# A decoder layer on one core: the down projection as seven block products, and indexer queries of 392 columns

## The chip, the core and the metric

The kernel runs on 1 core of one Trainium2 chip. The metric is the device time of one execution in microseconds (us); less is better. TensorE is called PE here (PEld is its weight load), VectorE DVE, ScalarE ACT, GpSimd POOL and SyncE SP.

## What is computed

One layer of a decoder for 512 prompt positions and 8 sample positions, model width 2048, everything in float32. The part that the change touches:

```python
def merge_and_ffn(h, attn_o, pool_o, ga, gb, b_gate, w_attn_out, w_pool_out, w_out, norm_ffn_g, w_up, w_down):
    ...
    h = h + jnp.einsum('btd,de->bte', merged, w_out)
    z = rms_norm(h, norm_ffn_g)
    a = jnp.square(jax.nn.relu(jnp.einsum('btd,df->btf', z, w_up)))
    return h + jnp.einsum('btf,fd->btd', a, w_down)

def indexer_scores(qi, wi, ki):
    s = jnp.einsum('bthi,bsi->bths', qi.astype(jnp.float32), ki.astype(jnp.float32)) * (IDX_DIM ** -0.5)
    return jnp.einsum('bths,bth->bts', jax.nn.relu(s), wi.astype(jnp.float32))
```

`w_up` is 2048 x 8192 and `w_down` 8192 x 2048. A query of the prompt attends to the 128 keys with the highest indexer scores among those at or before it, so the first 128 positions need no scores: they keep every key they see. A final RMS norm follows.

## The kernel before, in words

Activations lie transposed: features on the 128 partitions, the 520 positions (512 + 8) along the free axis as two halves f of 260 columns (256 of the prompt, 4 samples). To keep float32 accuracy each operand is split into a high and a low part (`hi`, `lo` of a weight, `fh`, `fl` of an activation), and each product of a 128x128 weight tile is three matmuls: high x high, high x low, low x high. Each matmul of the big projections has 260 columns.

Weights come as 2 MB loads on SP's queue into `raw` (two slots). ACT writes the high half (line 722, `split_high`), POOL subtracts it from the raw weights for the low half (line 1090, `split_low`), and PE multiplies (line 1801, `unit`). One load gives two units.

The stages: input projection with indexer, attention and pooling beside it; merge; output projection (the residual h goes to memory, `residual_scratch`); up projection; down projection; final norm. The up projection works in 32 sets of 256 output features, each by seven products of blocks (the Strassen-Winograd scheme) in place of eight: DVE forms the sums of weight blocks and all low halves there (lines 1612 to 1636), and the results go to memory (`ffn_scratch`).

The down projection runs in 8 groups of 1024 rows of `w_down` (`group`). For the group ahead, DVE applies relu and square (line 1720) and the factor `rvar`, the inverse variance of the norm (1723), ACT writes `fh` (1039), and DVE `fl` (1727). Each group has 8 units of 256 output features; a unit is 8 x 2 x 2 x 3 = 96 matmuls. DVE adds each PSUM result to `h` (line 1753), which was loaded with the residual at the start. There are 64 units. The last products are followed by transposes of `h` by PE (`y_turn`), the norm and the stores.

In the indexer stage eight units, one for each pair of query heads, compute the queries for all 520 columns; ACT copies the high halves (line 764), DVE subtracts the low ones (line 1362), and six score steps of the pair before are interleaved with each unit (line 1811).

The order on every engine is the order of the program. Engines wait on semaphores by count; each waits in order, so what stands behind a waiting instruction waits too.

Of the kernel before, what the change touches and what calls it, by code (L numbers as in the profile page):

```python
# [24 lines left out]
F32 = mybir.dt.float32  # L25
# [7 lines left out]
P = 128  # L33
# [46 lines left out]
DN_PAIRS = D // 512  # L80
DN_UNITS = 2 * DN_PAIRS
# [5 lines left out]
SUMS = {SEVENTH: 1, SIXTH: 2, FIFTH: 3, FOURTH: 4}  # L87

# [3 lines left out]
def program(nc, x_prompt, x_sample, cache_k, cache_v, cache_kidx, state_pool, page_table, norm_mix_g, w_in,  # L92
# [44 lines left out]
    craw = at("craw", [P, NJ, 2, HC], F32, R1 + 2 * Z)  # L137
    fh = [at("fh0", [P, NJ, 2, HC], F32R, R1 + 3 * Z), at("fh1", [P, NJ, 2, HC], F32R, R1)]
    fl = [at("fl0", [P, NJ, 2, HC], F32R, R1 + 4 * Z), at("fl1", [P, NJ, 2, HC], F32R, R1 + Z)]
    h = at("h", [P, KD, 2, HC], F32, R1 + 5 * Z)  # L140
    yrow = at("yrow", [P, 4, D], F32, R1 + 33280)
    ysam = at("ysam", [NB, D], F32, ZS)
    hS = at("hS", [P, KD, NB], F32, R1 + 66048)
# [6 lines left out]
    gfin = at("gfin", [P, D], F32, R2)  # L150
    ysq = at("ysq", [P, D], F32, R2 + 8192)
# [263 lines left out]
    s_rsq = sem("ffn_squared")  # L415
    s_rq = sem("ffn_scaled")
    s_fh = sem("ffn_high")
    s_fl = sem("ffn_low")
# [43 lines left out]

    def raw_unit(kind, u):
        return (wide if kind == "wide" else tall)(u % 2)((u // 2) % 2)
# [28 lines left out]

    TOP_PER = TOPK_S // 8 // QKV_IT

# [48 lines left out]
    def _(sp):  # L544
# [123 lines left out]
        up_store(UP_SETS - 1, 3)
        for s in range(2):
            sp.wait_ge(s_fst[s], 16 * (UP_SETS // 2))  # L670

        def down_loads(g, first=False, last=False):
            for k in range(DN_PAIRS):
                if not (first and k < 2):
                    sp.wait_ge(lo_done, g * DN_UNITS + 2 * (N_E + k) - 2)
                    down_load(g, k)
                if k == 1 and not last:
                    sp.wait_ge(s_fl, g * NJ + NJ)
                    ffn_in(g + 1)
# [20 lines left out]


    def landed(n):

        par = n % 2
        c = sum(2 if N_C <= m < N_C + C_PAIRS else 1 for m in range(par, n + 1, 2))
        return 16 * c
# [3 lines left out]
    def _(act):  # L710
# [51 lines left out]
        def queries_high(j):  # L762
            act.wait_ge(pe_halves, 2 * (2 * N_QI + j + 1))
            act.activation(qih[:, j, :].rearrange("p (f c) -> p f c", f=2), PP[:, j % 2, :, 0:HP], ACT.Copy)\
                .then_inc(s_qih, 1)
# [264 lines left out]
        with act.Fori(1, UP_LOOPS - 1) as it:  # L1030
            for i in range(28):
                up_slot(it, i)
        for i in range(24):
            up_slot(UP_LOOPS - 1, i)

        def ffn_split(g, par, c):
            act.wait_ge(s_rq, g * NJ + (c + 1))
            hold()
            act.activation(fh[par][:, c, :, :], craw[:, c, :, :], ACT.Copy).then_inc(s_fh, 1)

        act.wait_ge(up_done, UP_PRODUCTS - 4)
        for c in range(3):
            ffn_split(0, 0, c)
        act.wait_ge(up_done, UP_PRODUCTS - 2)
        split_high(2 * N_E, "tall")
        for c in range(3, NJ):
            ffn_split(0, 0, c)
        act.wait_ge(up_done, UP_PRODUCTS)

        def group(it, g2):  # L1050

            g = it * 2 + g2
            static = isinstance(it, int)
            for c in range(DN_UNITS):
                v = g2 * DN_UNITS + c + 1
                if static:
                    if not (g == E_GROUPS - 1 and c == DN_UNITS - 1):
                        split_high(2 * N_E + 2 * DN_UNITS * it + v, "tall")
# [1175 lines left out]
```

## Time and profile before

| | |
|---|---|
| time, median of 3 runs | 2960.77 us (2959.76 to 2961.19) |
| profiled execution | 2962.44 us, of which the span from first to last instruction 2960.7 us |
| PE busy | 2882.1 us, 97%, 23119 matmuls |
| PE weight loads busy | 2805.9 us, 95% |
| DVE, ACT, POOL busy | 1420.0 us (48%), 863.8 us (29%), 859.7 us (29%) |
| mean granted clock of PE | 0.993 |
| HBM | read 310.55 MB, written 41.19 MB |

The page of the profile gives busy times by engine, the span in 40 slices, the chain of work that ended last, the costliest groups of instructions (by line, engine and tiles, out<-in) and the DMA issues. The trace can be asked for the same by stretch (windows), for single instructions in order (timeline), and for all instructions of a line. "Idle before ... <-X" names what ended the engine's idle time. Consecutive matmuls overlap in these records, so what a matmul costs is read from the distance of their starts.

### The profile page before, as it was taken

Reading aid. Unit: us, or ns where it says so; the run is one execution under the profiler, and the core shown is the slowest. Engines: PE = TensorE matmul, PEld = TensorE weight load, DVE = VectorE, ACT = ScalarE, POOL = GpSimd, SP = SyncE. Lnnn points to the kernel's source line nnn. Section 1 sums busy time; section 2 is a strip of 40 time slices with the busy share of each in tenths; the row PEclk is TensorE's granted clock in tenths of the full one; section 3 lists DMA queues with packets and bytes.
Section 4 is the critical chain, followed back from the end, with each engine's and each line's share of the span. In section 5 each row is a group of like instructions: output and inputs, shape, how many; then the busy total and the mean of one; then the engine's idle time right before and its main releaser. Section 6 shows DMA issues by size and latency. Waiting matters only on the chain.

```text
span 2960.7 us, 53780 instructions
## 1 busy us (share of the span) xinstructions
PE 2882.1 (97%) x23119; PEld 2805.9 (95%) x23119; DVE 1420.0 (48%) x2186; ACT 863.8 (29%) x1055; POOL 859.7 (29%) x280
## 2 busy tenths in 40 slices
PE   6999999999999999999989999999999999999997
PEld 6998999999999979999989999999989999999997
DVE  4544765637455503331157777777762222322212
ACT  4123222222222214223343344444432222222212
POOL 3332332323225533333310000000024444444431
PEclk9999999999999999999999999999999999999999
DMA  5321332312225653334424434434463333333321
GB/s 185 107 72 58 123 100 76 96 63 81 93 76 200 221 176 108 129 122 129 130 86 135 136 121 138 136 122 136 136 223 110 108 126 115 115 115 109 120 100 59
DMA packets 268737, 354.80 MB, mean 120 GB/s; under 512 B 9706, under 2 KB 199346, under 8 KB 267225
## 3 DMA queue, kind: packets, MB, share of 16 engines
q1 hardware_dynamic: 232067, 296.01, 30.2%
q10 hardware_dynamic: 29262, 30.28, 3.1%
q0 software_dynamic: 7200, 25.30, 2.4%
q8 instruction: 183, 3.00, 0.4%
q14 instruction: 25, 0.20, 0.0%
HBM read 310.55 MB, written 41.19 MB: 119 GB/s over the span
## 4 chain that ended last, share of the span: by engine, by line
PE 85%; issue 5%; DVE 4%; POOL 2%; ACT 1%; DMA 1%; DVEq 1%; ACTq 0%; POOLq 0%; SPq 0%
PE PP L1801 57%; PE PP L2153 18%; PE AB L2153 3%; PE AB L1811 3%; POOL lo L1090 2%; PE AB L1986 1%; PE AB L2044 1%; DMA qb<-q_scratch 1%; PE AB L1979 1%; PE AB L1871 0%; DVE prod L1513 0%; DVE craw L1720 0%; ACT AB L743 0%; DVE scS L1448 0%; DVE lo L1612 0%
## 5 line engine op out<-in xcount | busy, mean ns | idle before, releaser
L1090 POOL TENSOR_TENSOR lo<-raw,hi 128x2048 fp32r<-128x2048 f32 x168 | 798.9, 4756 | 1966.5 <-ACT hi L722 1285.2
L722 ACT ACTIVATE hi<-raw 128x2048 fp32r<-128x2048 f32 x168 | 321.2, 1912 | 628.3 <-PE PP L1801 610.0
L1801 PE MATMUL PP<-zh,hi 128*128 128x260 f32 x2336 | 499.2, 295 | 2.0 <-DVE dheld L1302 1.1
L1801 PE MATMUL PP<-zh,lo 128*128 128x260 f32 x2336 | 471.0, 283 | 0.0
L1801 PE MATMUL PP<-zl,hi 128*128 128x260 f32 x2336 | 470.7, 283 | 0.0
L1801 PE MATMUL PP<-fh,hi 128*128 128x260 f32 x2048 | 413.9, 283 | 7.0 <-issue 5.0
L1801 PE MATMUL PP<-fh,lo 128*128 128x260 f32 x2048 | 413.5, 284 | 0.0
L1801 PE MATMUL PP<-fl,hi 128*128 128x260 f32 x2048 | 412.7, 283 | 0.0
L1801 PEld LDWEIGHTS PP<-zh,hi 128*128 128x128 f32 x2336 | 360.2, 189 | 29.9 <-issue 23.2
L1801 PEld LDWEIGHTS PP<-zh,lo 128*128 128x128 f32 x2336 | 361.1, 189 | 0.0
L1801 PEld LDWEIGHTS PP<-zl,hi 128*128 128x128 f32 x2336 | 360.9, 189 | 0.0
L1612 DVE TENSOR_TENSOR lo<-raw,hi 128x1024 fp32r<-128x1024 f32 x224 | 274.4, 1225 | 159.0 <-ACT hi L981 159.0
L1753 DVE TENSOR_TENSOR h<-PP,h 128x520 f32<-128x520 f32 x128 | 89.5, 700 | 500.6 <-PE PP L1801 500.6
L1801 PEld LDWEIGHTS PP<-fh,hi 128*128 128x128 f32 x2048 | 316.6, 189 | 7.7 <-issue 6.3
L981 ACT ACTIVATE hi<-raw 128x1024 fp32r<-128x1024 f32 x224 | 237.2, 1060 | 279.6 <-DVE raw L1629 75.6
L1801 PEld LDWEIGHTS PP<-fh,lo 128*128 128x128 f32 x2048 | 316.5, 189 | 0.0
L1801 PEld LDWEIGHTS PP<-fl,hi 128*128 128x128 f32 x2048 | 315.6, 189 | 0.0
L733 ACT COPY held<-eps 1x1 f32<-1x1 f32 x113 | 21.3, 188 | 370.8 <-PE PP L1801 255.2
L1801 PE MATMUL PP<-mgh,hi 128*128 128x260 f32 x512 | 104.7, 286 | 0.0
L1801 PE MATMUL PP<-mgh,lo 128*128 128x260 f32 x512 | 103.1, 283 | 0.0
L1801 PE MATMUL PP<-mgl,hi 128*128 128x260 f32 x512 | 103.1, 283 | 0.0
L2153 PE MATMUL PP<-a,hi 128*128 128x260 f32 x512 | 95.9, 287 | 5.8 <-DVE stg L1682 5.8
(381 smaller groups left out, 5199.9 us busy)
## 6 DMA issues: line engine op xcount, KB each, us to landing
raw<-in_w_in_dram SPq DMA_DIRECT2D x36, 2048.0 KB, 8.4
raw<-in_w_up_dram SPq DMA_DIRECT2D x32, 2048.0 KB, 9.0
raw<-in_w_down_dram SPq DMA_DIRECT2D x32, 2048.0 KB, 8.0
ffn_scratch<-stg SPq DMA_DIRECT2D x32, 520.0 KB, 2.8
craw<-ffn_scratch SPq DMA_DIRECT2D x16, 1040.0 KB, 6.3
raw<-in_w_out_dram SPq DMA_DIRECT2D x8, 2048.0 KB, 9.7
gates_scratch<-gst ACTq DMA_DIRECT2D x32, 260.0 KB, 3.4
raw<-in_w_attn_out_dram SPq DMA_DIRECT2D x8, 1024.0 KB, 5.4
```

The source lines that it names most:

```text
L722: act.activation(part(hi, kind, u), raw_unit(kind, u), ACT.Copy).then_inc(hi_done, 1)
L733: ins = act.copy(held[0:1, holds % 16:holds % 16 + 1], eps[0:1, :])
L981: act.activation(ring_hi[i % 4], up_weights(s, pos), ACT.Copy).then_inc(up_hi, 1)
L1090: pool.tensor_tensor(part(lo, kind, u), raw_unit(kind, u), part(hi, kind, u).bitcast(F32), ALU.subtract)\
L1612: dve.tensor_tensor(ring_lo[i % 4], up_weights(s, pos), ring_hi[i % 4].bitcast(F32), ALU.subtract)\
L1753: dve.tensor_tensor(hm, PP[:, e, :, 0:HC], hm, ALU.add).then_inc(drained[e], 1)
L1801: mm = pe.matmul(PP[:, slot, f, 0:HC], w[:, k, P * e:P * e + P], a[:, f, :], start=(k == 0 and n == 0), stop=(k == nk - 1 and n == 2))
L1811: mm = pe.matmul(out, sta(stas[a]), mov(movs[b]), start=(n == 0), stop=(n == 2))
L1979: mm = pe.transpose(AB[:, 2, P * t:P * t + P], pr[:, x % 2, P * t:P * t + P], ident[:, :])
L1986: mm = pe.matmul(AB[:, 3, 0:HD], pT[:, x % 2, P * t:P * t + P], vn[:, jj, t, HD * hh:HD * hh + HD], start=(t == 0), stop=(t == i))
L2044: mm = pe.matmul(AB[:, 2 + c, :], pz[:, f, b, :], kv[:, (2 * b + f) % 4, 512 * c:512 * c + 512], start=(b == 0 and f == 0), stop=False)
L2153: mm = pe.matmul(out, w[:, k, :], a, start=(k == 0 and n == 0 and not onto), stop=(k == KH - 1 and n == 2), skip_group_check=onto or opens)
```

## The change

The down projection now works in 64 sets `S` (8 groups of 1024 rows, each with 8 sets of 256 output features). A set is one 1 MB load of `w_down` into one of three buffers `dnraw`, cut into four blocks of 4 x 128 rows by 128 columns, and seven products of 4 x 3 = 12 matmuls of 260 columns (`dn_product`). The activations of a group are four blocks A11, A12, A21, A22 (4 tiles of 128 rows by half of the positions) from which the operands A11, S2, A12, S3, S1, A22, S4 are made once for all 8 sets of a group:

- ACT: relu and square of each block, the high parts of the seven operands (each 128x1040), the high halves of all seven weight operands of a set (`dn_split`, 128x512) and a copy of the first product (`p1d`).
- DVE: the block sums S1 to S4 of the activations in two halves, the four weight sums T1 to T4 (`weights_sum`), the low halves of weight operands 0 to 3, and six accumulations of PSUM into `h` a set (`accumulate`; plain copies in the first group).
- POOL: the low parts of the seven operands, the low halves of weight operands 4 to 6, and the addition of the first product to three quarters of a set's results (`add_p1`, 128x780).

The factor `rvar` and the residual are applied at the end, set by set in the last group (`scale`, `add_residual`, `finish`); the residual goes to `hres` for that. The operands of group 0 are prepared within the last loop of the up projection.

The indexer's query units leave out the first 128 prompt positions: one matmul of 392 columns per weight tile and term in place of two of 260 (`index_unit`).

Cut to its core, engine by engine. The products, their banks and the columns:

```diff
+DN_OPERANDS = ("A11", "S2", "A12", "S3", "S1", "A22", "S4")
+    DN_A, DN_B, DN_D = BANK_A, BANK_B, BANK_C
+    DN_OUT = (DN_A, DN_B, DN_A, DN_D, DN_B, DN_D, DN_B)
+    H21_B, H11_A, H22_D, H22_B, H21_D, H12_B = range(1, 7)
...
+    QI_COLS = slice(P, 2 * HC)
+    QI_N = 2 * HC - P
```

ACT:

```diff
+        for S in range(DN_ALL):
+            g, s = divmod(S, DN_SETS)
+            for p in range(7):
+                act.wait_ge(up_done, dn_done(S, p))
+                if p == 0:
+                    if S >= 2:
+                        act.wait_ge(s_p1a, S - 1)
+                    act.activation(p1d[:, S % 2], DN_A, ACT.Copy).then_inc(s_p1c, 1)
+                if S < DN_ALL - 1:
+                    dn_split(S + 1, p)
+                if g < E_GROUPS - 1 and (s, p) in prepare:
+                    step, name = prepare[(s, p)]
+                    step(g + 1, name)
```

POOL:

```diff
+        prepare = {3: "A11", 4: "A12", 5: "S3", 6: "S1", 7: "S2"}
+        for S in range(DN_ALL):
+            g, s = divmod(S, DN_SETS)
+            if s == 0 and g:
+                operand(g, "A22")
+                operand(g, "S4")
+            elif s in prepare and g < E_GROUPS - 1:
+                operand(g + 1, prepare[s])
+            elif g == E_GROUPS - 1 and s >= 2:
+                add_residual(s - 2)
+            if S:
+                add_p1(S - 1)
+            if S < DN_ALL - 1:
+                for p in range(4, 7):
+                    dn_split(S + 1, p)
```

DVE:

```diff
+        prepare = {2: "S3", 3: "S1", 5: "S2", 6: "S4"}
...
+            for p in range(7):
+                if p:
+                    accumulate(S, p)
+                if not last:
+                    if p == 0:
+                        weights_sum(S + 1, T3)
+                    elif p < 5:
+                        dn_split(S + 1, p - 1)
+                    if p == 1:
+                        weights_sum(S + 1, T2)
+                    elif p == 4:
+                        weights_sum(S + 1, T1)
+                    elif p == 5:
+                        weights_sum(S + 1, T4)
+                if chunk and p in (0, 6):
+                    operand_sum(g + 1, chunk, slice(0, 2) if p == 0 else slice(2, 4))
```

PE:

```diff
+        def index_unit(u, hooks):
+                for n, (w, a) in enumerate(((h_w, mh), (h_w, ml), (l_w, mh))):
+                    mm = pe.matmul(PP[:, u % 2, 0, 0:QI_N], w[:, k, :], a, start=(k == 0 and n == 0),
+                                   stop=(k == KD - 1 and n == 2))
...
+            pe.wait_ge(*dn_low(S, p))
+            if p == 0:
+                pe.wait_ge(*((up_out, dn_out(S - 1, H11_A)) if S else (s_c11, UP_SETS)))
+            elif p == 1:
+                pe.wait_ge(up_out, dn_out(S - 1, H12_B) if S else 5 * UP_SETS - 5 + U2_OUT)
+            elif p == 2:
+                pe.wait_ge(s_p1c, UP_SETS + S + 1)
+            elif p == 3:
+                pe.wait_ge(up_out, dn_out(S - 1, H21_D) if S else 5 * UP_SETS - 5 + U4_OUT)
+            else:
+                pe.wait_ge(up_out, dn_out(S, {4: H21_B, 5: H22_D, 6: H22_B}[p]))
```

`dn_low(S, p)` is the count that the low half of weight operand p reaches, on DVE's semaphore for p under 4 and on POOL's for the others; `dn_out(S, x)` is that of accumulation x on DVE.

DVE in the down projection. Before, the work of one unit and the group ahead (`craw` the activations, `fl` their low part, `PP` PSUM):

```order
L1720 SCALAR_TENSOR_TENSOR craw<-craw 128x520
L1723 TENSOR_TENSOR craw<-craw,rvar 128x520
L1753 TENSOR_TENSOR h<-PP,h 128x520 x2
L1727 TENSOR_TENSOR fl_81<-craw,fh_79 128x520
L1720 SCALAR_TENSOR_TENSOR craw<-craw 128x520
```

Now, from the sum T3 of one set to its sum T4 (`dnraw` the weights, `dnh` and `dnl` their high and low halves):

```order
L1908 TENSOR_TENSOR dnraw_105<-dnraw_105 128x4x128
L1985 TENSOR_TENSOR h<-PP,h 128x260
L1901 TENSOR_TENSOR dnl_115<-dnraw_105,dnh_108 128x512
L1912 TENSOR_TENSOR dnraw_105<-dnraw_105 128x4x128
L1985 TENSOR_TENSOR h<-PP,h 128x260
L1901 TENSOR_TENSOR dnl_116<-dnraw_105,dnh_109 128x512
L1985 TENSOR_TENSOR h<-PP,h 128x260
L1901 TENSOR_TENSOR dnl_117<-dnraw_105,dnh_110 128x512
L1985 TENSOR_TENSOR h<-PP,h 128x260
L1901 TENSOR_TENSOR dnl_118<-dnraw_105,dnh_111 128x512
L1916 TENSOR_TENSOR dnraw_105<-dnraw_105 128x4x128
L1985 TENSOR_TENSOR h<-PP,h 128x260
```

Five operations a unit, three of them with two SBUF inputs, became fourteen a set, eight of them with two SBUF inputs, and the accumulations now stand between the splits.

POOL in the down projection. Before, one subtraction a unit:

```order
L1090 TENSOR_TENSOR lo<-raw,hi 128x2048
L1089 REGISTER_ALU
L1090 TENSOR_TENSOR lo<-raw,hi 128x2048
L1244 REGISTER_ALU
L1244 COMPARE_AND_BRANCH
```

Now, two sets (`dl` an operand's low part, `p1d` the copy of the first product):

```order
L1388 TENSOR_TENSOR dl_93<-craw_122,dh_81 128x1040
L1400 TENSOR_TENSOR h<-h,p1d 128x780
L1393 TENSOR_TENSOR dnl_119<-dnraw_107,dnh_112 128x512
L1393 TENSOR_TENSOR dnl_120<-dnraw_107,dnh_113 128x512
L1393 TENSOR_TENSOR dnl_121<-dnraw_107,dnh_114 128x512
L1388 TENSOR_TENSOR dl_97<-craw_123,dh_85 128x1040
L1400 TENSOR_TENSOR h<-h,p1d 128x780
```

The one long operation became four shorter ones and, in most sets, an operand's low part; all of them read two SBUF tiles.

## Rows read from the trace of the kernel before

**Rows 1.** The page: the chain by line, and one of the DMA issues (KB, us to landing).
```profile
PE PP L1801 57%; PE PP L2153 18%; PE AB L2153 3%; PE AB L1811 3%; POOL lo L1090 2%; PE AB L1986 1%; PE AB L2044 1%; DMA qb<-q_scratch 1%; PE AB L1979 1%; PE AB L1871 0%; DVE prod L1513 0%; DVE craw L1720 0%; ACT AB L743 0%; DVE scS L1448 0%; DVE lo L1612 0%
...
raw<-in_w_down_dram SPq DMA_DIRECT2D x32, 2048.0 KB, 8.0
```

**Rows 2.** Windows (us; busy us of PE, PEld, DVE, ACT, POOL; clock; DMA).
```profile
172.00:310.00 138.00, 137.87 (x920) 118.08 (x919) 52.49 (x72) 41.55 (x65) 37.18 (x9) 1.00 0.22 69
...
2185.00:2190.00 5.00, 0.24 (x1) 0.27 (x2) 5.00 (x3) 0.34 (x1) 4.50 (x1) 0.72 1.05 393
2190.00:2195.00 5.00, 5.00 (x27) 5.00 (x28) 4.90 (x9) 1.72 (x6) 0.00 (x0) 0.59 1.05 394
2195.00:2200.00 5.00, 4.02 (x32) 3.65 (x31) 2.94 (x5) 3.00 (x4) 0.69 (x1) 1.00 0.30 71
...
2206.00:2850.00 644.00, 644.00 (x5361) 644.00 (x5362) 184.22 (x278) 147.47 (x166) 283.05 (x56) 1.00 0.32 112
```

**Rows 3.** Timeline of one down unit (start, us, engine, line, operation).
```profile
2506.10 1.92 ACT L722 ACTIVATE hi<-raw 128x2048 fp32r<-128x2048 f32 x1 [8.12 <-PE PP L1801]
...
2508.05 0.70 DVE L1723 TENSOR_TENSOR craw<-craw,rvar 128x520 f32<-128x520 f32 x1
...
2508.10 5.13 POOL L1090 TENSOR_TENSOR lo<-raw,hi 128x2048 fp32r<-128x2048 f32 x1 [6.40 <-ACT hi L722]
...
2511.87 0.70 DVE L1753 TENSOR_TENSOR h<-PP,h 128x520 f32<-128x520 f32 x1 [3.12 <-PE PP L1801]
...
2517.63 1.92 ACT L722 ACTIVATE hi<-raw 128x2048 fp32r<-128x2048 f32 x1 [8.12 <-PE PP L1801]
```

**Rows 4.** The chain in order of time (start, us, what).
```profile
1598.22 17.25 PE PP L2153 x144
1615.47 2.87 PE AB L2153 x24
...
2925.73 8.65 PE PP L1801 x72
```

**Rows 5.** Timeline of PE in the indexer stage.
```profile
213.88 0.33 PE L1811 MATMUL AB<-kih,qil 64*128 64x384 f32 x1
214.06 0.33 PE L1811 MATMUL AB<-kil,qih 64*128 64x384 f32 x1
```

**Rows 6.** Timeline, all engines, where the down projection starts.
```profile
2185.01 4.50 POOL L1090 TENSOR_TENSOR lo<-raw,hi 128x2048 fp32r<-128x2048 f32 x1 [681.32 <-PE PP L2153]
2185.32 4.75 DVE L1720 SCALAR_TENSOR_TENSOR craw<-craw 128x520 f32<-128x520 f32 x1
...
2190.10 0.70 DVE L1723 TENSOR_TENSOR craw<-craw,rvar 128x520 f32<-128x520 f32 x1
...
2190.72 0.69 DVE L1727 TENSOR_TENSOR fl<-craw,fh 128x520 fp32r<-128x520 f32 x1
```

**Rows 7.** Instructions by line (DVE; ns min/median/max), lines 1345 and 1572.
```profile
L1345 DVE TENSOR_TENSOR ub<-ub x20: 685/693/4978, 68.5 to 166.2; 128x512 f32<-128x512 f32 x20
...
L1572 DVE TENSOR_TENSOR mgl<-gab,mgh x8: 686/2158/3964, 1159.0 to 1305.8; 128x520 f32 x8
```

**Rows 8.** Groups by form (busy us, mean ns; idle before).
```profile
L1039 ACT ACTIVATE fh<-craw 128x520 fp32r<-128x520 f32 x64 | 40.5, 633 | 0.0
...
L1676 DVE TENSOR_TENSOR u<-PP,p1c 128x260 f32<-128x260 f32 x32 | 13.6, 426 | 2.9
...
L890 ACT ACTIVATE gab<-gab 128x1040 f32<-128x1040 f32 x8 | 8.6, 1072 | 30.7 <-DVE mgl L1572 22.4 <-DMA gab<-gates_scratch 8.3
...
L1118 POOL TENSOR_TENSOR lo<-raw,hi 128x1024 fp32r<-128x1024 f32 x1 | 2.4, 2354 | 17.2 <-ACT hi L753 17.2
```

**Rows 9.** Timeline of PE from the up to the down projection.
```profile
2184.49 0.28 PE L2153 MATMUL PP<-a,lo 128*128 128x260 f32 x1
2189.76 0.77 PE L1801 MATMUL PP<-fh,hi 128*128 128x260 f32 x2 [4.98 <-issue]
```

More of the change, by code:

```diff
@@ L79 @@
 E_GROUPS = FF // FFG
-DN_PAIRS = D // 512
-DN_UNITS = 2 * DN_PAIRS
+DN_SETS = D // 256
+DN_ALL = E_GROUPS * DN_SETS
 KH = KD // 2
@@ L461, in tall, with landed @@
         return lambda slot: raw[:, slot, :].rearrange("p (k c) -> p k c", k=8)[:, :, 256 * u_half:256 * u_half + 256]
+    def landed(n):
+        par = n % 2
+        c = sum(2 if N_C <= m < N_C + C_PAIRS else 1 for m in range(par, n + 1, 2))
+        return 16 * c
     def raw_unit(kind, u):
@@ L1033, in _ @@
+        early = {7: (relu, "A11"), 8: (relu, "A21"), 9: (square, "A11"), 10: (square, "A21"), 11: (relu, "A22"),
+                 12: (square, "A22")}
         for i in range(24):
             up_slot(UP_LOOPS - 1, i)
[L1036 to L1043, printed above, removed]
@@ L1044, in _ @@
-        act.wait_ge(up_done, UP_PRODUCTS - 2)
[L1045 to L1058, printed above, removed]
-                else:
-                    split_high(2 * N_E + v, "tall", it, 2 * DN_UNITS)
-                if not (static and g == E_GROUPS - 1):
-                    ffn_split(g + 1, (g2 + 1) % 2, c)
@@ L1064, in _ @@
-        with act.Fori(0, E_GROUPS // 2 - 1) as it:
-            for g2 in range(2):
-                group(it, g2)
-        for g2 in range(2):
-            group(E_GROUPS // 2 - 1, g2)
+            if i in early:
+                early[i][0](0, early[i][1])
+            elif i == 21:
+                operand(0, "A11")
+            elif i == 22:
+                relu(0, "A12")
+            elif i == 23:
+                square(0, "A12")
+                operand(0, "S2")
+        act.wait_ge(up_done, UP_PRODUCTS - 3)
@@ L2187, in _, with dn_operand @@
[L2187 to L2196 removed]
+        def dn_operand(g, name):
+            if g == 0 and name in ("S1", "S3"):
+                pe.wait_ge(s_al, 6 if name == "S1" else 7)
+            else:
+                pe.wait_ge(s_fl, op_low(g, name))
@@ L2197, in _ @@
+        for S in range(DN_ALL):
+            for p in range(7):
+                dn_product(S, p)
+                if p == 3 and S >= DN_ALL - DN_SETS + 3:
+                    s = S % DN_SETS - 3
+                    pe.wait_ge(s_fa, s + 1)
+                    for e in range(2):
+                        y_turn(0, 2 * s + e)
+        pe.wait_ge(s_fm, DN_SETS + 4)
+        pe.wait_ge(s_fa, DN_SETS - 2)
         for t in range(5):
@@ L2201, in _ @@
                 pe.wait_ge(s_hs, 1)
-            for m in range(0 if t else KD - 2, KD):
+            for m in range(0 if t else KD - 6, KD):
                 mm = y_turn(t, m)
```

456 lines of the change are left out of this document (335 added, 121 removed).

## The prediction, made before the changed kernel was run

> **What bounds the kernel now.** I read the chain that ended last first [rows 1]: most of it is PE at two lines, 1801 (the helper behind all ordinary products, the down projection among them) and 2153 (the up projection). Busy shares say little for PE, whose matmuls overlap, so I went on to the windows by stage [rows 2]. Between 2206 and 2850 us PE is busy in all 644 us at a granted clock of 1.00, DVE in 184, ACT in 147, POOL in 283: the down projection is bound by PE, and what counts is how fast its units follow each other. The timeline of one unit gives that [rows 3]: ACT's weight split, released by PE, stands at 2506.10 and 2517.63, so a unit of 96 matmuls takes 11.53 us, 0.1201 us a matmul, and the 64 units cost 737.9 us. The up projection already works with seven products, and the chain in order of time [rows 4] shows a set of 144 + 24 matmuls every 20.12 us, 0.1198 each: block products cost PE nothing extra as long as weights arrive. The last row of that group ends the down projection at 2934.38. In the indexer stage, 172 to 310 us [rows 2], PE is busy 137.87 of 138 us; matmuls of 384 columns follow each other there after 0.18 us [rows 5].
>
> One thing more has to be seen, since the change gives DVE and POOL far more to do. In [rows 6] POOL subtracts from 2185.01 to 2189.51. DVE's line 1720, which reads two SBUF tiles, starts at 2185.32 and lasts 4.75 us: it ends 0.56 after POOL. The like-sized DVE operations behind it take 0.70 and 0.69 with POOL idle. [Rows 7] say the same of two other lines: one shape, 693 ns in the median, 4978 at most; another 686 at least, 2158 in the median. It works the other way too [rows 3]: POOL's subtraction at 2508.10, 0.05 after DVE's line 1723 began, takes 5.13 us and ends 4.48 after DVE's. But line 1753 at 2511.87, which reads PSUM and one SBUF tile, takes its 0.70 us in the middle of it. So DVE and POOL operations with two SBUF inputs take turns, whole instructions at a time. The Trainium skill ("SBUF — State Buffer", section "Who interferes with whom") has this as a rule: a DVE instruction with two SBUF inputs contends with a GpSimd instruction that reads SBUF, and the one that comes second waits. The trace agrees, with the 4.75 us above, and the rule speaks against this change: by it the turns counted below add up, and without it the sum would be that of rival (a).
>
> **The change, part by part.** *PE.* Down: 64 sets of 7 x 12 = 84 matmuls in place of 64 units of 96. At 0.1201 us that is 10.09 us a set, 645.7 us in all, if weights and banks are always ready: 92.2 us less.
>
> *Indexer.* Eight units issue 48 matmuls of 392 columns in place of 96 of 260. Scaling 0.18 us by 392/384 gives 0.184, so 8.83 us instead of 11.52: 2.7 us x 8 = 21.6 us off the path, between 19 (0.19 a matmul) and 25 (0.175). ACT's and DVE's extra copy a unit hide: they are busy 42 and 52 of the 138 us there [rows 2].
>
> *DVE and POOL in the down projection.* This is the term that decides. Per set DVE has four weight sums and four splits of 512 elements, half-sums of 520 in half of the sets (8 a group of 8 sets, so one a set on average), and six accumulations of 260 from PSUM. POOL has three splits of 512, the addition of P1 (780), and 7 operand splits of 1040 a group. All but the accumulations read two SBUF tiles. Alone a DVE one takes 0.69 [rows 7]; having waited for POOL it holds the turn 0.55. An accumulation is 0.43 (line 1676, [rows 8]). POOL needs 4.48 us for 2048 elements behind a DVE operation, so 1.12, 1.71 and 2.28 us for 512, 780 and 1040; the 1024-element row, 2.35 us alone, is in line with that [rows 8]. The sum of turns a set: DVE 9 x 0.55 = 4.95, POOL 3 x 1.12 + 1.71 + 7/8 x 2.28 = 7.07, together 12.0 us. That is above PE's 10.09, so **the set can't be bound by PE**; 12.0 is the floor. Before, the same sum was 3 x 0.55 + 4.5 of 11.53 us.
>
> The floor is reached only if the turn never lies idle. DVE is in order, so I lay out one set, with one operand split and no half-sums; t = 0 is the end of its product 1, and POOL is in the second of the next weights' splits until 0.8. Accumulation 1 ends at 0.5, split 0 at 1.35. POOL's third split holds until 2.47; T2 ends at 3.02; POOL's operand holds until 5.30, with accumulation 2 beneath it; split 1 ends at 5.85; POOL's P1 addition holds until 7.56, accumulation 3 beneath it; split 2 ends at 8.11. POOL's next split needs the sum T1, so now DVE runs alone: accumulation 4 at 8.55, split 3 9.25, T1 9.95, accumulation 5 10.4, T4 11.1. POOL then holds until 12.22, accumulation 6 beneath it until 11.55, and the T3 for the set after that ends at 12.77. PE's next product 1 writes the bank that accumulation 6 empties, so it runs from 11.65 to 13.1, and accumulation 1 waits for it: the set takes 13.1 us, and POOL is again 0.8 from the end of its second split. Half-sums add about 1.4, a second operand 1.8, none takes 1.7 away; over the eight sets of a group 14.9, 11.4, 12.8, 14.5, 13.1, 14.5, 14.5, 13.1, mean 13.6. DVE instructions back to back start 0.07 before the one ahead ends (2190.10 + 0.70 against 2190.72, [rows 6]), four or five times a set, so I take **13.3 us**. Ends: 12.0, and 14.6, which is the floor with all six accumulations (2.58) outside POOL's turns. Down: 64 x 13.3 = 851.2 us, **113.3 more** than before (31.4 to 196.5 more).
>
> *ACT, SP, queues.* ACT has seven splits (0.63 for 520 elements), one P1 copy and 15/8 steps of 1040 (1.07) a set [rows 8]: 6.8 us, hidden below 12. SP sends 64 loads of 1 MB, each when the set three before has its last low half, two sets ahead of use, and 2 MB land in 8.0 us [rows 1]: hidden. The residual (4 MB) comes in the last group beside them, before its first reader two sets later.
>
> *Ends.* From the last up matmul, 2184.77 [rows 9], to 2934.38 [rows 4] are 749.6 us, 11.7 more than 64 units: PE waits for group 0. After the change DVE's last up set gets 13 us of sums and splits more (eight of 0.69, six of 1040 elements, by my estimate 1.25 each) and POOL's four operand splits block it 9 us, where before there were 24 operations of about 0.6 and one POOL split; I take 2 us more, bounds 11.7 less and 12 more. Behind the last product stand two short operations in place of one, and six turns of tiles in place of two: 2 us.
>
> **Sum.** The profiled execution took 2962.44 us (span 2960.7). 2962.44 + 113.3 - 21.6 + 4 = 3058.1; it lies 1.7 above the median shown, 2960.77, so **3056 us**; by the ends of the set's price 2975 to 3140. About 0.2% (6 us) is what a measurement can tell from no change.
>
> **Rivals.**
> (a) *PE stays the bound* (faster): POOL's work, which has slack of most of a set before PE needs it, falls into DVE's pauses and the turns cost nothing; it decides if the turns of DVE and POOL together take under 10.09 us a set. Then 645.7: 2960.77 - 92.2 - 21.6 + 4 = 2851 us. For it: the up projection runs so, with DVE busy; against it: POOL is idle there, and every row with POOL active shows full blocking. 0.12.
> (b) *The turn is packed nearly perfectly*, 12.0 to 12.3 a set, and the start of the stage gains the 11.7 us: 2960 to 2975 us. 0.08, of which 0.05 within 0.2%.
> (c) *PE's clock falls as well.* It fell to 0.72 and 0.59 after an idle 4.98 us, and stood at 1.00 where PE was busy 4.02 of 5 us [rows 2, 9]. My set has a PE pause of 2.1 us (product 5 waits for accumulation 3), between the two. At the lower level, 1.2 GHz, a set's products take 20.2 us; in a quarter of the sets that is 16 x 6.9 = 110 us on top: 3166 us. 0.10.
> My forecast keeps 0.70. The range leaves out (a) and most of (c): 2965 to 3140. Faster 0.12, same 0.05, slower 0.70 + 0.03 + 0.10 = 0.83.
>
> **What would show it.** Right: sets 12 to 14.6 us apart; low-half subtractions on DVE with means well above 0.69 and ends 0.55 behind POOL's; POOL's splits above 1.25 us; PE idle two to four us a set, released by DVE's accumulations; the indexer's matmuls 0.18 apart. Wrong: sets at 10.1 us with DVE's subtractions at 0.69 (a), or a granted clock below 0.95 through the stage (c).

## The result, and the profile after

The changed kernel takes 3152.53 us (median of 4 runs, 3143.74 to 3162.47) against 2960.27 us for the kernel before beside it: ratio 1.0651, 95% interval 1.0612 to 1.0689. The forecast of 3056 us had the direction; its range ended 12 us short. Times are medians; one execution of the second kernel of experiment 5 took 5628 us where its other three took 3138 to 3141, for a reason that is not known, and is left out. The profiled execution of the changed kernel took 3143.74 us (span 3142.0), against 2962.44 before.

The page: busy time by engine, PE's row and the clock's row of the 40 slices, and the chain by engine and line.

```profile
PE 2866.3 (91%) x21967; PEld 2770.5 (88%) x21967; DVE 2063.4 (66%) x2849; ACT 1087.0 (35%) x1503; POOL 1128.5 (36%) x531
...
PE   6999999999999999999899999998878777777776
...
PEclk9999999999999999999999999999898988988898
...
PE 66%; DVE 19%; issue 8%; ACT 4%; POOL 2%; DMA 1%; DVEq 1%; ACTq 0%; POOLq 0%; SPq 0%
```

PE did 1152 matmuls fewer than before and the kernel is slower: in the last third, the down projection, PE is busy in most slices 70 to 80% and its clock is not always granted. DVE owns 19% of the chain. The windows (us; busy us of PE, PEld, DVE, ACT, POOL; clock; DMA) of the indexer and of two stretches of the down stage:

```profile
172.00:290.00 118.00, 117.51 (x597) 92.77 (x596) 57.24 (x78) 42.11 (x72) 36.38 (x12) 1.00 0.26 84
...
2300.00:2500.00 200.00, 157.85 (x1163) 154.88 (x1162) 180.26 (x205) 82.97 (x134) 123.10 (x67) 0.91 0.27 85
2500.00:2700.00 200.00, 159.10 (x1133) 156.36 (x1134) 173.54 (x206) 86.62 (x138) 116.84 (x65) 0.88 0.28 90
```

Against [rows 2], where the same stage had PE busy in all of the time at a clock of 1.00 and DVE in 29% of it, DVE now fills 87 to 90% and the clock stands at 0.88 to 0.91. The price of a set is read from ACT's copy of P1, one a set (line; min/median/max ns, first and last start):

```profile
L1205 ACT ACTIVATE p1d<-PP x64: 360/388/392, 2168.0 to 3100.8; 128x260 f32<-128x260 f32 x64
```

(3100.8 - 2168.0) / 63 is **14.81 us a set**; 13.3 were forecast. Groups by form in the down stage (busy us, mean ns; idle before), and the longest waits (us in total, times, longest):

```profile
L1393 POOL TENSOR_TENSOR dnl<-dnraw,dnh 128x512 fp32r<-128x512 f32 x190 | 278.7, 1483 | 360.9 <-ACT dnh L1162 360.6
L1901 DVE TENSOR_TENSOR dnl<-dnraw,dnh 128x512 fp32r<-128x512 f32 x252 | 267.8, 1063 | 31.3 <-ACT dnh L1162 30.1
...
L1985 DVE TENSOR_TENSOR h<-PP,h 128x260 f32<-128x260 f32 x349 | 147.0, 421 | 70.0 <-PE PP L2493 68.4
L1912 DVE TENSOR_TENSOR dnraw<-dnraw 128x512 f32<-128x512 f32 x63 | 145.0, 2301 | 2.2
L1400 POOL TENSOR_TENSOR h<-h,p1d 128x780 f32<-128x780 f32 x63 | 143.0, 2270 | 0.0
```
```profile
ACT dnh L1162 <- DVE dnraw L1912: 328.5, 63, 7.8
...
PE PP L2493 <- DVE h L1985: 173.7, 59, 4.8
```

The same shape that takes 0.69 us alone [rows 7] now takes 1.06 in DVE's splits and 2.30 in the sum T2 (line 1912); POOL's split takes 1.48. Accumulations from PSUM (line 1985) are 0.42, untouched. PE waits for these 59 times in the 64 sets, up to 4.8 us. Counted in the trace with the first group's plain copies, it waits ahead of product 5 in every set: 191.9 us in all, 3.0 in the mean. One such pause, first POOL, then DVE, then PE (start, us):

```profile
2494.27 2.88 POOL L1388 TENSOR_TENSOR dl<-craw,dh 128x1040 fp32r<-128x1040 f32 x1
2497.12 2.27 POOL L1400 TENSOR_TENSOR h<-h,p1d 128x780 f32<-128x780 f32 x1
```
```profile
2495.13 2.58 DVE L1901 TENSOR_TENSOR dnl<-dnraw,dnh 128x512 fp32r<-128x512 f32 x1
2497.74 2.20 DVE L1912 TENSOR_TENSOR dnraw<-dnraw 128x512 f32<-128x512 f32 x1
2499.86 0.41 DVE L1985 TENSOR_TENSOR h<-PP,h 128x260 f32<-128x260 f32 x1
...
2501.31 0.42 DVE L1985 TENSOR_TENSOR h<-PP,h 128x260 f32<-128x260 f32 x1
```
```profile
2501.87 0.36 PE L2493 MATMUL PP<-dh,dnh 128*128 128x260 f32 x1 [4.82 <-DVE h L1985]
...
2503.10 0.42 PE L2493 MATMUL PP<-dh,dnh 128*128 128x260 f32 x1
2503.31 0.42 PE L2493 MATMUL PP<-dl,dnh 128*128 128x260 f32 x1
...
2505.64 0.28 PE L2493 MATMUL PP<-dh,dnh 128*128 128x260 f32 x1
2505.77 0.28 PE L2493 MATMUL PP<-dl,dnh 128*128 128x260 f32 x1
```

And the windows of the matmuls behind the pause:

```profile
2501.80:2505.50 3.70, 3.63 (x18) 3.66 (x19) 3.11 (x6) 1.50 (x3) 0.58 (x1) 0.55 0.02 4
2505.60:2508.00 2.40, 2.40 (x22) 2.40 (x21) 2.40 (x4) 1.16 (x2) 1.05 (x2) 1.00 0.00 0
```

POOL's operand split ends at 2497.15, DVE's split 0 at 2497.71; POOL's P1 addition at 2499.39, T2 at 2499.94, 0.55 to 0.56 later each. Only then come accumulations 2 and 3, and product 5 starts after 4.82 us without work. Its matmuls are 0.21 us apart at a granted clock of 0.55 to 2505.5, nearly all of it at the lower level, 1.2 GHz; from 2505.6 the clock is 1.00, 2.4 GHz, and they are 0.12 to 0.13 apart. So the pause is paid for a second time behind it.

**Where the time went**, of the 181.3 us between the two profiled executions: 64 sets of 14.81 in place of 64 units of 11.53 are 209.9 more. The stage's start gives 10.2 back: from the last matmul of the up projection to the last of the down projection are 949.3 us, 1.5 over the 64 sets, where the kernel before had 11.7. The last up matmul ends 20.1 earlier (2164.70 against 2184.77), the tail is 1.65 longer. Together 181.3.

### The profile page after: what moved, and what is told of

Read it like the earlier page. It is cut to its first block, busy times and chain, and to the rows that moved or that the text cites. A ratio compares the mean times of both kernels' runs of the same rounds, so it can differ in the third digit from the quotient of the medians.

```text
span 3142.0 us, 53442 instructions
## 1 busy us (share of the span) xinstructions
PE 2866.3 (91%) x21967; PEld 2770.5 (88%) x21967; DVE 2063.4 (66%) x2849; ACT 1087.0 (35%) x1503; POOL 1128.5 (36%) x531
## 4 chain that ended last, share of the span: by engine, by line
PE 66%; DVE 19%; issue 8%; ACT 4%; POOL 2%; DMA 1%; DVEq 1%; ACTq 0%; POOLq 0%; SPq 0%
PE PP L2083 28%; PE PP L2450 16%; PE PP L2493 9%; DVE dnl L1901 6%; DVE dnraw L1912 5%; PE AB L2450 3%; PE PP L2107 2%; PE AB L2093 2%; ACT dnh L1162 2%; POOL lo L1232 2%; DVE h L1985 1%; PE AB L2283 1%; DVE dnraw L1908 1%; PE AB L2341 1%; DVE dnraw L1919 1%
## 5 line engine op out<-in xcount | busy, mean ns | idle before, releaser
L1232 POOL TENSOR_TENSOR lo<-raw,hi 128x2048 fp32r<-128x2048 f32 x104 | 479.1, 4607 | 841.6 <-ACT hi L825 841.6
L2493 PE MATMUL PP<-dh,dnh 128*128 128x260 f32 x1792 | 554.0, 309 | 200.8 <-DVE h L1985 173.7
L2493 PEld LDWEIGHTS PP<-dh,dnh 128*128 128x128 f32 x1792 | 378.2, 211 | 214.4 <-issue 214.0
L2493 PE MATMUL PP<-dh,dnl 128*128 128x260 f32 x1792 | 543.8, 303 | 0.0
L2493 PE MATMUL PP<-dl,dnh 128*128 128x260 f32 x1792 | 543.7, 303 | 0.0
L1162 ACT ACTIVATE dnh<-dnraw 128x512 fp32r<-128x512 f32 x448 | 268.7, 623 | 550.9 <-DVE dnraw L1912 332.0
L1393 POOL TENSOR_TENSOR dnl<-dnraw,dnh 128x512 fp32r<-128x512 f32 x192 | 282.4, 1487 | 363.0 <-ACT dnh L1162 362.7
L2493 PEld LDWEIGHTS PP<-dl,dnh 128*128 128x128 f32 x1792 | 377.7, 211 | 0.0
L2493 PEld LDWEIGHTS PP<-dh,dnl 128*128 128x128 f32 x1792 | 376.2, 210 | 0.0
L1901 DVE TENSOR_TENSOR dnl<-dnraw,dnh 128x512 fp32r<-128x512 f32 x256 | 273.2, 1067 | 33.0 <-ACT dnh L1162 31.8
```

What stands on the lines that cost most here:

```text
L1162: act.activation(dnh[p][:, :, :], dn_weights(S, p), ACT.Copy).then_inc(up_hi, 1)
L1232: pool.tensor_tensor(part(lo, kind, u), raw_unit(kind, u), part(hi, kind, u).bitcast(F32), ALU.subtract)\
L1393: pool.tensor_tensor(dnl[p][:, :, :], dn_weights(S, p), dnh[p][:, :, :].bitcast(F32), ALU.subtract)\
L1901: dve.tensor_tensor(dnl[p][:, :, :], dn_weights(S, p), dnh[p][:, :, :].bitcast(F32), ALU.subtract)\
L2493: mm = pe.matmul(DN_OUT[p], w[:, k, :], a[:, k, :], start=(opens and k == 0 and n == 0), stop=(k == 3 and n == 2), skip_group_check=True)
```

## The experiments

Theory: DVE and POOL take turns as forecast, and low clock behind PE's pauses comes on top. Rivals: the clock is only a consequence; DVE's own order sets the pace, whatever POOL does.

**1. Queries alone.** The kernel before with the indexer's part of the change. Its first down matmul stands at 2164.16, 25.6 us before that of [rows 9], and 640 us of down projection behind it show PE busy in all 640:

> The kernel before with the 392-column indexer queries alone; the down projection stays the old one with two products of 260 columns and four banks a unit. My theory (PE is the bound in both stages and the indexer gain reaches the end of the kernel undiminished): 20.1 us less, as the changed kernel's down stage began 20.07 us earlier, so 2940 us, ratio 0.993. Rival (the earlier start is given back, because group 0's half-sums, the first down weights or the code of the next stage are then not ready): 2955 to 2961 us, no difference.

Measured: 2938.58 us, ratio 0.9925 (0.9912 to 0.9939), 21 us less; the two profiled executions lie 24.7 us apart. The indexer's part gains what it was priced at, within the few us by which these numbers differ, and the down projection gives nothing of it back.

**2. Down projection alone.** The changed kernel with the old queries, one execution:

> The changed kernel with the old indexer queries (two products of 260 columns), so the down projection's change alone. If the two edits add up: 20 us above the changed kernel's 3152.5, 3165 to 3180 us, and the first p1d copy 20 us later. Rival (the late sets of the down stage swallow the indexer's gain): 3145 to 3160 us.

Measured: 3165.24 us, sets of 14.71. It is 12.7 above the changed kernel's median and 21.5 above its profiled execution, at the lowest end of what the first theory expected. The changed kernel's own executions spread over 19 us, so this run settles nothing; the first p1d copy stands 24.7 us later (2192.7), where the first theory has 20.

**3. The pause filled.** Matmuls that nobody reads, into an unused PSUM bank ahead of product 5's wait:

```diff
             else:
+                if p == 5 and S:
+                    for _ in range(6 if s == 1 else 16):
+                        pe.matmul(BANK_D, dnh[p][:, 0, :], dh[op_slot(g, name)][:, 0, :], start=True, stop=True)
                 pe.wait_ge(up_out, dn_out(S, {4: H21_B, 5: H22_D, 6: H22_B}[p]))
```

> The changed kernel, with matmuls that nobody reads (16 a set, 6 in every second set of a group) put ahead of product 5's wait for its bank; they write a PSUM bank that the down stage does not use, so PE is busy in its pause. Theory C (the fall of PE's clock to 1.2 GHz after the pause is a cause of its own: a set whose products run slow empties its banks late): low clock nearly gone from the stage, sets at 13.1 to 13.5 us in place of 14.8, 64 x 1.5 = 95 us less, 3040 to 3075 us. Rival D (DVE and POOL set the pace in every set, and the slow clock lies beside their turns): the clock is 1.00 again, but sets stay at 14.6 to 15 us and the time at 3140 to 3170 us. Between them, the share of the excess that the clock owns can be read off.

Measured: 3107.10 us, ratio 1.0502 (1.0486 to 1.0519), 45 us under the changed kernel; sets 14.15. Neither end: the clock owns a share, not all. One of the four executions had a mean granted clock of 0.944, the others 0.988, and took no longer (3109.16 against 3104.82 to 3111.01); no trace of it is kept, so where its clock was low is not known, and a mean clock alone does not give a time. Since some sets still fell to 1.2 GHz, a second run matched the filling to each set's pause:

```diff
-                    for _ in range(6 if s == 1 else 16):
+                    for _ in range((20, 12, 16, 36, 24, 26, 36, 24)[s]):
```

> As the run that filled the pause ahead of product 5, with the filling matched to what was left of each set's pause there: 20, 12, 16, 36, 24, 26, 36 and 24 matmuls over the eight sets of a group. It gives the price of the set with the clock out of the way. Theory M (two shares: the turns alone cost 13.9 us a set, which is what the sets at full clock took in that run, and the low clock the rest of 14.8): no low clock left in the stage, sets of 13.8 to 14.1 us, 3085 to 3105 us. Rival C (all of the excess over 13.3 is the clock, and what stood above it at full clock came from low clock in the set before): 13.3 to 13.5 us, 3050 to 3070 us. Rival F (the filling itself holds PE up): the time goes up from 3107 us, by 0.12 us for each matmul too many, and product 5 starts after its bank was emptied.

Measured: 3097.07 us, ratio 1.0456 (1.0439 to 1.0474). The windows of this run, in the columns of above:

```profile
2300.00:2500.00 200.00, 193.40 (x1563) 189.66 (x1563) 189.88 (x215) 85.05 (x139) 132.65 (x70) 1.00 0.28 89
2500.00:2700.00 200.00, 191.89 (x1542) 187.29 (x1541) 186.72 (x218) 89.94 (x145) 131.73 (x69) 1.00 0.31 98
```
```profile
L1205 ACT ACTIVATE p1d<-PP x64: 362/368/391, 2173.3 to 3053.9; 128x260 f32<-128x260 f32 x64
```
```profile
PE PP L2496 <- DVE h L1985: 24.2, 52, 2.0
```

The clock is 1.00, a set takes (3053.9 - 2173.3) / 63 = 13.98 us, and 55 us are gone. 52 times PE still waited for an accumulation behind the filling; counted with the first group's copies, it waited ahead of product 5 in 60 of the 64 sets, so there the filling held nothing up. **Theory M holds: of the 1.51 us that a set took over forecast, 0.83 are the clock and 0.68 the turns.** DVE's splits stayed at 1.09 us there, so the clock is not what makes them wait. It does shift single turns: the sum T4, the last of a set, takes 1.13 us in the changed kernel and 0.68 here, where PE's last products are no longer slow.

**4. POOL's reads taken away.** First its three weight splits, then all that it reads in the stage (but for the six residual additions of the last group), each replaced by filling the tiles with zeros:

```diff
-            pool.tensor_tensor(dnl[p][:, :, :], dn_weights(S, p), dnh[p][:, :, :].bitcast(F32), ALU.subtract)\
-                .then_inc(lo_done, 1)
+            pool.memset(dnl[p][:, :, :].bitcast(F32), 0.0).then_inc(lo_done, 1)
```

> The changed kernel with POOL's three weight splits a set replaced by filling the same tiles with zeros, which reads no SBUF; so the low halves of weight operands 4 to 6 are left out of the result. POOL's operand splits and P1 additions stay. Turn theory (DVE and POOL operations with two SBUF inputs take turns): 3 x 1.12 = 3.4 us of turns a set go, sets of 10.3 to 11.7 us, 2840 to 2940 us. Rival (DVE's own fourteen operations in order, with ACT's answers between them, are the chain that sets the pace, whatever POOL does): sets stay at 13 us or more, over 3030 us.

> The changed kernel with every POOL subtraction and addition of the down stage (weight splits, operand splits, P1 additions) replaced by filling the same tiles with zeros; so low halves of four weight and seven operands, and P1's part in three products, are left out of the result. Turn theory: DVE is alone, 9 x 0.62 + 6 x 0.43 = 8.2 us a set, PE is the bound, sets of 10.1 to 10.6 us, no pause ahead of product 5, clock 1.00, 2830 to 2870 us. Rival (DVE's serial order and ACT's answers): 12 to 13 us a set, 2950 to 3030 us, with the pause still there.

Measured, one execution each: 3017.39 us with sets of 12.78, and 2854.51 us with sets of 10.31. The second run's windows and DVE's split:

```profile
2300.00:2500.00 200.00, 198.38 (x1645) 197.78 (x1644) 156.00 (x293) 116.46 (x191) 62.53 (x99) 1.00 0.40 131
2500.00:2700.00 200.00, 198.92 (x1653) 198.56 (x1652) 157.49 (x296) 123.29 (x198) 57.97 (x93) 1.00 0.40 129
```
```profile
L1899 DVE TENSOR_TENSOR dnl<-dnraw,dnh 128x512 fp32r<-128x512 f32 x250 | 176.7, 707 | 32.5 <-ACT dnh L1162 32.5
```

With DVE's work unchanged and POOL reading nothing, PE is the bound and rival (a)'s 2851 us is met to 4 us: DVE's own order is not a bound. The fills are also shorter than POOL's subtractions (0.53 against 1.48 us a split), so this run alone can't tell POOL's reads from POOL's time; the last run of experiment 6, where POOL does all its work and a set takes as little, can. The zero fill does not hold DVE up (0.707 us). The Trainium skill ("SBUF — State Buffer", "Who interferes with whom") has this too: a GpSimd instruction that only writes does not contend with DVE's second input. But the first run missed: 3.4 us of turns went, and only 2.0 us a set. Its turns sum to 8.7, below PE's 10.1, and the sets took 12.78, with the granted clock at 0.95. POOL's operand split and P1 addition still stood side by side at the head of the set, with DVE's split 0 and T2 behind them, and accumulations 2 and 3 behind those (POOL, then DVE):

```profile
2538.50 2.43 POOL L1388 TENSOR_TENSOR dl<-s3d,dh 128x1040 fp32r<-128x1040 f32 x1
2540.89 2.32 POOL L1399 TENSOR_TENSOR h<-h,p1d 128x780 f32<-128x780 f32 x1
```
```profile
2539.94 1.53 DVE L1900 TENSOR_TENSOR dnl<-dnraw,dnh 128x512 fp32r<-128x512 f32 x1
2541.51 2.25 DVE L1911 TENSOR_TENSOR dnraw<-dnraw 128x512 f32<-128x512 f32 x1
```

**The sum of turns is a floor, not a price.**

**5. DVE reads less.** ACT writes the high halves of operands 0 to 3 a second time, into PSUM, and DVE subtracts from there:

```diff
+            if through_psum(S, p):
+                act.activation(high_bank(p).bitcast(F32R), dn_weights(S, p), ACT.Copy)
             act.activation(dnh[p][:, :, :], dn_weights(S, p), ACT.Copy).then_inc(up_hi, 1)
```

> The changed kernel, in whose groups 0 to 6 ACT writes the high half of weight operands 0 to 3 a second time, into a PSUM bank each, and DVE's splits subtract from there, so that they read one SBUF tile and one PSUM bank; POOL does all that it did. ACT gets 4 x 0.63 = 2.5 us more a set. Turn theory (only DVE operations with two SBUF inputs wait for POOL): four of nine DVE turns a set go, 5 x 0.55 + 7.07 = 9.8 us, PE is the floor again at 10.1, sets of 11 to 12.5 us, DVE's splits at 0.69 each whatever POOL does, pause and low clock mostly gone, 2940 to 3030 us. Rival (any DVE operation that reads an SBUF tile of the weights waits, and only the accumulations do not): splits keep a mean above 1.0 us, sets of 14.5 us or more, over 3120 us.

Measured: 3042.71 us, ratio 1.0277 (1.026 to 1.0295); groups 0 to 6 have sets of 12.8, the last, without the PSUM tiles, 15.4. DVE's groups:

```profile
L1910 DVE TENSOR_TENSOR dnl<-dnraw,AB 128x512 fp32r<-128x512 f32 x209 | 143.2, 685 | 103.0 <-ACT dnh L1170 102.1
...
L1916 DVE TENSOR_TENSOR dnraw<-dnraw 128x512 f32<-128x512 f32 x54 | 86.9, 1610 | 0.0
```

A subtraction with one input in PSUM takes 0.685 us whatever POOL does; the sum T3 beside it, with both in SBUF, 1.61. The mechanism is as expected; the sets are 0.3 us and the time 13 us above the end of what was expected. That the turns which were left stand in the wrong place is one reading; the clock, 0.98 in the stage and 0.87 in the last group, has a part in it that was not separated. The next run shows what the place of the turns can do. It moves the P1 addition from POOL to DVE, which lowers the sum to 9.1:

```diff
                 if p:
                     accumulate(S, p)
+                elif S:
+                    add_p1(S - 1)
```

> As the run with the high halves in PSUM, and the addition of P1 (780 elements) is moved from POOL to DVE as well, at the start of the next set. Turns: DVE 5 x 0.55 + about 1.0, POOL 3 x 1.12 + 7/8 x 2.28 = 5.4, together 9.1 us a set, under PE's 10.1. Turn theory: sets of 10.4 to 11.5 us, 2870 to 2950 us, which could beat both kernels. Rival (DVE in order, now with 9.4 us of work a set, answers PE later): sets at or above those of the run before, 12 us and more, 2990 us or more.

Measured: 3138.82 us, ratio 1.0598 (1.0577 to 1.0619), sets of 14.70: 96 us *slower* than the run before it. One set's head, POOL and then DVE:

```profile
2588.86 4.96 POOL L1401 TENSOR_TENSOR dnl<-dnraw,dnh 128x512 fp32r<-128x512 f32 x3 [7.09 <-ACT dnh L1170]
2593.78 2.87 POOL L1396 TENSOR_TENSOR dl<-s3d,dh 128x1040 fp32r<-128x1040 f32 x1
```
```profile
2589.36 1.60 DVE L1992 TENSOR_TENSOR h<-h,p1d 128x780 f32<-128x780 f32 x1
2590.89 1.78 DVE L1908 TENSOR_TENSOR dnraw<-dnraw 128x512 f32<-128x512 f32 x1
2592.59 1.78 DVE L1934 TENSOR_TENSOR craw<-craw 128x520 f32<-128x520 f32 x1
2594.30 0.41 DVE L1985 TENSOR_TENSOR h<-PP,h 128x260 f32<-128x260 f32 x1
```

POOL had stood idle for 7.09 us, waiting for high halves, and then issued three splits in a row just where DVE had three operations with two SBUF inputs in a row. They alternate, 1.7 us each, and accumulation 1 waits behind all of them, to 2594.30. Low clock is in the 96 us too (0.93 to 0.95 here, 0.98 in the run before); how much of them it makes was not separated.

**6. The sums in PSUM.** So the operations ahead of accumulations were freed: from set 1 on, T3 and T2 are written to PSUM, T2, T1 and T4 take one input from there, and the high halves of operands 0 and 2 stay in PSUM as in the fifth experiment. T1 can then follow T2 at once. The lines with a minus stay in use for set 0.

```diff
-                ins = dve.tensor_tensor(b12, b22, b12, ALU.subtract)
+                    ins = dve.tensor_tensor(SUM3, b22, b12, ALU.subtract)
...
-                ins = dve.tensor_tensor(b11, b12, b11, ALU.add)
+                    ins = dve.tensor_tensor(SUM2, SUM3, b11, ALU.add)
...
-                ins = dve.tensor_tensor(b12, b22, b11, ALU.subtract)
+                    ins = dve.tensor_tensor(b12, b22, SUM2, ALU.subtract)
...
-                ins = dve.tensor_tensor(b21, b21, b11, ALU.subtract)
+                    ins = dve.tensor_tensor(b21, b21, SUM2, ALU.subtract)
```

> The changed kernel (queries included), from set 1 on with the weight sums T3 and T2 written to PSUM banks in place of SBUF, T1 and T4 taken from there, and the high halves of operands 0 and 2 given to DVE in PSUM banks too (two ACT copies of 0.59 us a set), T1 moved up behind T2. Of DVE's operations only T3 and the half-sums (one a set on average) still read two SBUF tiles; POOL does all that it did. Turns: 2 x 0.55 + 7.07 = 8.2 us a set, DVE in all 9 x 0.69 + 6 x 0.43 = 8.8, ACT 8.0, all under PE's 10.1. Turn theory (what DVE reads decides, and DVE's position behind POOL's turns): sets of 10.2 to 11.2 us, pauses under 1 us, clock 1.00, 2855 to 2925 us, below both kernels. Rival (DVE in order: T3, T2, T1 stand ahead of accumulation 1 and T3 waits behind POOL's splits, as in the run with P1 on DVE): sets of 12 us and more, 2970 us or more.

Measured: 2896.16 us, ratio 0.9777 (0.9763 to 0.979), sets of 10.79. What was left stood in three of the four sets of a group with two half-sums, 12.41, 11.25 and 11.54 us; there a half-sum waited behind POOL's operand split, ahead of accumulation 1. It was moved:

```diff
-                if chunk and p in (0, 6):
+                if chunk and p in (5, 6):
```

> As the run with the sums in PSUM (2896 us, sets of 10.79), with the first half-sum of a set moved from product 0's place on DVE to product 5's, where POOL waits for weights. There the sets with two half-sums took 12.41, 11.25 and 11.54 us, because a half-sum waited 1.7 us behind POOL's operand split, ahead of the accumulation that product 4 waits for. Turn theory: these three sets fall to 10.3 to 10.8 us, the mean to 10.3 to 10.5, 20 to 30 us less, 2865 to 2880 us. Rival (the half-sum meets POOL's weight splits at its new place and T3 behind it comes later): the pauses move to product 4 of the next set, 2890 to 2905 us.

Measured: **2860.92 us, ratio 0.9663 (0.965 to 0.9676)**, 4 us under the expected range. Its windows, its sets, and DVE's groups:

```profile
2300.00:2500.00 200.00, 199.20 (x1646) 198.16 (x1645) 177.87 (x298) 136.78 (x229) 165.44 (x97) 1.00 0.42 132
2500.00:2700.00 200.00, 199.46 (x1652) 198.76 (x1651) 176.40 (x293) 144.27 (x239) 161.71 (x96) 1.00 0.41 132
```
```profile
L1218 ACT ACTIVATE p1d<-PP x64: 357/388/393, 2173.4 to 2821.1; 128x260 f32<-128x260 f32 x64
```
```profile
L1926 DVE TENSOR_TENSOR AB<-dnraw 128x512 f32<-128x512 f32 x63 | 96.5, 1532 | 0.0
...
L1929 DVE TENSOR_TENSOR AB<-AB,dnraw 128x512 f32<-128x512 f32 x63 | 44.1, 699 | 2.2
L1932 DVE TENSOR_TENSOR dnraw<-dnraw,AB 128x512 f32<-128x512 f32 x63 | 43.3, 687 | 2.2
```

PE is busy 99.6% of the stage's middle at a clock of 1.00, POOL does all that it did in the changed kernel, and is busy 81 to 83% of it; a set takes 10.28 us. T3 (1.53 us) and the half-sums still wait, and there is room for that. PSUM isn't the only thing that changed: with T1 earlier POOL gets its high halves earlier and waits 107.9 us for them in the stage, 360.6 in the changed kernel. What each of the two is worth was not separated. This version beats both kernels: it computes the whole reference, 99 us under the kernel before and 78 under the queries alone.

The runs in one table. Turns are summed by the prediction's prices; the table's sets are means of the distances of the P1 copies.

| run | turns, us a set | granted clock, 2300 to 2700 us | set, us | time, us |
|---|---|---|---|---|
| changed kernel | 12.0 | 0.91, 0.88 | 14.81 | 3152.5 |
| pause filled by set | 12.0 | 1.00 | 13.98 | 3097.1 |
| high halves in PSUM, P1 on DVE | 9.1 | 0.95, 0.93 | 14.70 | 3138.8 |
| high halves in PSUM | 9.8 | 0.98 | 12.8 (groups 0 to 6) | 3042.7 |
| POOL's weight splits off | 8.7 | 0.95 | 12.78 | 3017.4 |
| sums in PSUM | 8.2 | 1.00 | 10.79 | 2896.2 |
| the same, half-sums later | 8.2 | 1.00 | 10.28 | 2860.9 |
| POOL's reads off | 0 (but for the last group) | 1.00 | 10.31 | 2854.5 |

Where the clock is below 1.00, the set holds the price of low clock beside that of the turns.

## Why the prediction was right, and where it was wrong

*Right: the indexer* (-21.6 us forecast, 21 measured alone), *the bound* ("the set can't be bound by PE"), *the mechanism* (DVE ends 0.55 behind POOL; splits at 1.06, POOL's at 1.48, and with POOL's reads off rival (a)'s time to 4 us), *ACT and the queues* (no DMA among the long waits).

*Wrong: the step "I take 13.3 us" a set.* It measured 14.81, which is 64 x 1.51 = 97 us more. With the ends, 12.5 better than forecast, and the indexer, 1.5 worse, the forecast of 3058.1 for the profiled execution becomes 3144, and it took 3143.74; the median of the changed kernel is 9 us longer, and no trace of the longer executions is kept. Two things are in the 97 us.

The larger, 0.83 us a set or 53 in all, is the clock. The sum took every matmul of the stage at 0.1201 us. The text had seen a pause of 2.1 us a set between the two rows on the clock, and put its fall into a rival that excludes the forecast; in fact both hold: the signs named for the forecast came (sets apart, splits, ends behind POOL's), and so did the sign named for (c), a clock below 0.95. The pause ahead of product 5 was 3.0 us in the mean and up to 4.8. Rival (c)'s price, 1.7 us a set, was twice too high the other way: it counted whole sets at 1.2 GHz. The clock stood near 0.89 over the stage's 949 us, so about 0.11 x 949 = 104 us of full speed were missing, and only 55 came back when it was restored. The pauses hold little of the rest: of 205 us at 1.2 GHz in the trace of the stage, PE was busy in 182. So most of it must have lain beside turns that took as long anyway; that is inferred and not tested.

The smaller, 0.68 us a set or 44, is the layout. It put split 0 behind POOL's second weight split, T2 behind the third, split 1 behind the operand split and split 2 behind the P1 addition. In the traces DVE stands one operation further back, or more. Set 28 of the run with the pause filled by set, POOL and then DVE:

```profile
2561.99 3.45 POOL L1393 TENSOR_TENSOR dnl<-dnraw,dnh 128x512 fp32r<-128x512 f32 x2
2565.39 2.89 POOL L1388 TENSOR_TENSOR dl<-craw,dh 128x1040 fp32r<-128x1040 f32 x1
2568.25 2.32 POOL L1400 TENSOR_TENSOR h<-h,p1d 128x780 f32<-128x780 f32 x1
```
```profile
2564.54 1.44 DVE L1901 TENSOR_TENSOR dnl<-dnraw,dnh 128x512 fp32r<-128x512 f32 x1
2566.01 2.82 DVE L1912 TENSOR_TENSOR dnraw<-dnraw 128x512 f32<-128x512 f32 x1
...
2569.59 1.53 DVE L1901 TENSOR_TENSOR dnl<-dnraw,dnh 128x512 fp32r<-128x512 f32 x1 [0.42 <-ACT dnh L1162]
```

Split 0 ends 0.54 us behind POOL's third split, T2 0.55 behind the operand split, split 1 0.55 behind the P1 addition. In the changed kernel the P1 addition held up T2 in 29 of 63 sets, split 1 in 26 and split 0 in 7; split 2, as laid out for a set with an operand split, in none. So accumulation 3, which product 5 waits for, stands behind the P1 addition's turn, where the layout had it beneath. What sets DVE back are the half-sums: with the clock at 1.00 all 56 of them waited behind one of POOL's weight splits. Only in the sets at a group's start, with no half-sum ahead, does split 2 stand behind the P1 addition there, as laid out. "Half-sums add about 1.4" was a flat surcharge. Distances of the P1 copies in one group (sets 24 to 31; forecast with 0.3 off):

| set of the group | 0 | 1 | 2 | 3 | 4 | 5 | 6 | 7 |
|---|---|---|---|---|---|---|---|---|
| forecast | 14.6 | 11.1 | 12.5 | 14.2 | 12.8 | 14.2 | 14.2 | 12.8 |
| clock at 1.00 (pause filled by set) | 14.29 | 12.06 | 12.81 | 15.06 | 13.20 | 13.78 | 15.25 | 15.48 |
| changed kernel | 16.51 | 11.59 | 13.35 | 16.11 | 14.89 | 13.29 | 17.07 | 16.36 |
| sums in PSUM, half-sums later | 9.44 | 10.11 | 10.11 | 10.11 | 10.50 | 10.11 | 10.11 | 10.92 |

With the clock at 1.00, sets 3, 5 and 6, which have the same parts, take 0.9 more, 0.4 less and 1.0 more than forecast. In sets 3 and 6 two half-sums stand ahead of split 0, one of them from the end of the set before; in set 5 only one does. That a half-sum is paid by where it stands is read from this order, not tested by itself in the changed kernel; moving half-sums was tested only in the last version. Set 4, near its forecast, and set 7, 2.7 above it, show how little a single distance of P1 copies says: DVE's waits are the same in both (T2 2.82 and 2.80 us), and from the start of product 5 to the next one they take 13.79 and 13.91. So the near hit of set 4, 13.2 where 13.1 were laid out, is luck: the order of its turns was not the one laid out.

*Ends*: forecast 4 us more, measured 8.5 less (10.2 less at the start, 1.65 more at the tail), inside the bounds given. The changed kernel's first down matmul follows 0.12 us behind the last up matmul.

*The range* left the clock out, beyond a tenth of the chance, and ended at 3140.

## What to carry to other kernels

Count which DVE operations read two SBUF tiles while POOL reads SBUF, but don't price them by their sum: look at what stands behind a waiting one on DVE, since DVE is in order, and at whether PE needs that. Moving one input of such an operation to PSUM frees it, and it pays first for those ahead of an accumulation; here that, with the half-sums moved back, turned 6.5% slower into 3.4% faster with the same work on POOL. A PE pause in every set of the stage must be priced with the clock behind it, on top of the forecast and not as its rival; filling it with unread matmuls was worth 55 us before the cause was removed.

## What the runs showed that was not expected

Taking work from POOL to DVE cost 96 us although it lowered the sum of turns. DVE with one input in PSUM (0.685 and 0.687 us), or with one input and its output there (0.699), is as fast in f32 as with all in SBUF: 0.69 for 512 elements. And low clock cost half of what its share of full speed says: 55 us of some 104.
